# The opening stage of a two-block hybrid network: who computes the modulation, and what else is done there

### What is the reference?

```python
def rmsnorm(x, g):
    return x * lax.rsqrt(jnp.mean(x * x, axis=-1, keepdims=True) + EPS) * g
def modulate(x, g, shift, scale):
    return rmsnorm(x, g) * (1 + scale) + shift
# per layer: 6 modulation vectors of 1024 for latent tokens (c) and for context tokens (c_ctx)
mod_l = silu(c) @ mod_w[layer] + mod_b[layer]          # mod_w: 1024 x 6144
mod_c = silu(c_ctx) @ mod_w[layer] + mod_b[layer]
# first mixer: h = modulate(x, g, shift, scale); h @ even_w_in ; 256 context + 256 latent tokens
...
```

### What was edited?

Of the sixteen modulation blocks ten go to TensorE (blocks 0 to 7, the shift, and 14 and 15) and six to VectorE (8 to 13). The stream is reordered: five pairs of a TensorE and a VectorE block, then the three first product blocks, then the last six modulation blocks. The tokens are loaded ahead of the third block, the columns and one small table behind the tenth. The squares get four buffers instead of two. In the opening stage VectorE also makes the eight norms and the three first low parts, ScalarE the three first high parts. TensorE gets sixteen filler matmuls in the opening stage, and eight instead of 24 behind the barrier. Behind the barrier a subclass `Modulate` only scales, shifts and splits.

```diff
-MOD_PE = 4
-SQUARES_AT = 2
+SCALE_PE = 2
+MOD_PE = list(range(KD)) + list(range(MOD_FIRST - SCALE_PE, MOD_FIRST))
+EARLY = 5
...
-STREAM = spread_among(blocks_of("mod0")[:MOD_PE], blocks_of("mod0")[MOD_PE:MOD_FIRST]) + blocks_of("even_in")[:TOGETHER] \
+STREAM = [k + side for k in range(EARLY) for side in (0, KD)] + blocks_of("even_in")[:TOGETHER] \
+    + [k + side for k in range(EARLY, KD) for side in (0, KD)] \
...
+class Modulate(Normalise):
+    def scalar(self, act):
+        K = self.K
+        act.wait_ge(*self.scaled.at(1))
+        for k in range(KD):
+            for a, b, which in REGIONS:
+                part = self.place[k][:, a:b]
+                ins = act.activation(part, part, ACT.Identity, bias=K.mod[:, 0, k, which:which + 1],
+                                     scale=self.amp[:, which, k:k + 1])
+            ins.then_inc(*self.whole.up())
+            if k != 1:
+                self.high_part(act, max(k - 1, 0))
+        self.high_part(act, KD - 1)
+    def high_part(self, act, k):
+        act.wait_ge(*self.whole.at(k + 1))
+        act.activation(self.parts[k][0], self.place[k], ACT.Copy).then_inc(*self.high.up())
+    def norm(self, dve, k):
+        pass
...
-            self.place([K.take(T - t0) for _ in range(3 if beside else 2)])
+            self.place([K.take(T - t0) for _ in range(3 if beside else 5)])
...
         def _(sync):
             modulator.load(sync)
+            load_weights(K, sync, 2 - RING)
+            sync.dma_start(K.x[:], K.dram["tokens"]).then_inc(*tokens.up(16))
+            load_weights(K, sync, EARLY)
             sync.dma_start(K.cols[:], K.dram["columns"]).then_inc(*loads.up(16))
             sync.dma_start(a2[0:49, :], K.dram["gla_a2"]).then_inc(*loads.up(16))
-            load_weights(K, sync, 0)
-            sync.dma_start(K.x[:], K.dram["tokens"]).then_inc(*tokens.up(16))
-            load_weights(K, sync, MOD_FIRST)
+            load_weights(K, sync, MOD_FIRST + TOGETHER)
...
         def _(act):
...
+            for g in parts:
+                place = PLACE[PRODUCT_BLOCKS[g]]
+                wait_loaded(K, act, place)
+                act.activation(K.w_hi[:, g, :], K.ring[:, place % RING, :], ACT.Copy).then_inc(*K.high_done.up())
...
         def _(pe):
-            for b in on_tensor[:SQUARES_AT]:
-                modulator.sum(pe, b)
+            modulator.sum(pe, on_tensor[0])
             pe.wait_ge(*ones.at(1))
+            for _ in range(16):
+                pe.matmul(K.bank[:, 1, 0:P], K.ones[:], K.ones[:], start=True, stop=True)
             for k in range(KD):
                 sums.add(pe, k)
-            for b in on_tensor[SQUARES_AT:]:
+                if k % 4 == 3:
+                    modulator.sum(pe, on_tensor[1 + k // 4])
+            for b in on_tensor[3:]:
                 modulator.sum(pe, b)
...
         def _(dve):
-            for b in blocks:
+            for b in blocks[:EARLY]:
                 modulator.block(dve, PLACE[b], b)
-            dve.wait_ge(*loads.at(16))
+            dve.wait_ge(*rstd_made.at(1))
+            for k in range(KD):
+                dve.tensor_tensor(rows[k], K.x[:, k, :], f["lf"], ALU.mult)
+                if k < TOGETHER:
+                    dve.wait_ge(K.high_done.sem, k + 1)
+                    dve.tensor_tensor(K.w_lo[:, k, :], K.ring[:, PLACE[PRODUCT_BLOCKS[k]] % RING, :],
+                                      K.w_hi[:, k, :].bitcast(F32), ALU.subtract).then_inc(K.low_done.sem, 1)
+            for b in blocks[EARLY:]:
+                modulator.block(dve, PLACE[b], b)
+            dve.wait_ge(*loads.at(32))
             modulator.end(dve, blocks)
-            modulator.take_sums(dve, MOD_PE)
+            modulator.take_sums(dve)
...
-                 Normalise(K, 0, "mix_g0", (0, 0, 8), rows, rstd=f["lf"]), gla, banks=4, acc_slots=4, fill=24, tail=12)
+                 Modulate(K, 0, "mix_g0", (0, 0, 8), rows, rstd=f["lf"]), gla, banks=4, acc_slots=4, fill=8, tail=12)
```

More of the change, by code:

```diff
@@ L197, in __init__ @@
         self.parts_used = []
-        self.n_product_blocks, self.last_place = 0, MOD_FIRST
+        self.n_product_blocks, self.last_place = 0, MOD_FIRST + TOGETHER
         self.pool = [count(f"stage_signal{i}") for i in range(80)]
@@ L769, in block, with take_sums @@
                                      ALU.mult, ALU.mult, accum_out=K.mod[:, layer, j, c:c + 1]).then_inc(*K.mod_done.up())
-    def take_sums(self, dve, n):
+    def take_sums(self, dve):
         K = self.K
         dve.wait_ge(*K.mod_summed.now())
-        m = K.mod[:, 0, 0:n, :]
-        dve.tensor_tensor(m, K.bank[:, 0, 0:2 * n].rearrange("p (j c) -> p j c", c=2), last(K.col("mod_b0", 0, n), 2),
-                          ALU.add)
+        for a, b in ((0, KD), (MOD_FIRST - SCALE_PE, MOD_FIRST)):
+            m = K.mod[:, 0, a:b, :]
+            dve.tensor_tensor(m, K.bank[:, 0, 2 * a:2 * b].rearrange("p (j c) -> p j c", c=2),
+                              last(K.col("mod_b0", a, b - a), 2), ALU.add)
     def end(self, dve, blocks):
@@ L955, in __init__ @@
         if not first:
-            self.place([K.take(T - t0) for _ in range(3 if beside else 2)])
+            self.place([K.take(T - t0) for _ in range(3 if beside else 5)])
     def place(self, rows):
-        self.sq, self.acc = rows[0:2], rows[-1]
+        self.sq, self.acc = rows[:-1], rows[-1]
+        self.n_sq = len(self.sq)
     def borrow(self, rows, finished):
@@ L968, in square @@
             act.wait_ge(*self.added.at(k - 2))
-        if not self.beside and k >= 2:
-            act.wait_ge(*self.summed.at(k - 1))
+        if not self.beside and k >= self.n_sq:
+            act.wait_ge(*self.summed.at(k - self.n_sq + 1))
         if k == 0:
             act.preload_act_table_set(LOG_EXP)
-        out = self.acc if self.beside and k == 0 else self.sq[k % 2]
+        out = self.acc if self.beside and k == 0 else self.sq[k % self.n_sq]
         act.activation(out, self.K.x[:, k, self.t0:T], ACT.Square).then_inc(*self.squared.up())
@@ L980, in add @@
         pe.wait_ge(*self.squared.at(k + 1))
-        self.total(pe, self.sq[k % 2], k == 0, k == KD - 1).then_inc(*self.summed.up())
+        self.total(pe, self.sq[k % self.n_sq], k == 0, k == KD - 1).then_inc(*self.summed.up())
     def scalar(self, act, item, emptied):
@@ L996, in vector @@
                 dve.wait_ge(*self.added.at(k - 1))
-            dve.tensor_tensor(self.acc, self.acc, self.sq[k % 2], ALU.add).then_inc(*self.added.up())
+            dve.tensor_tensor(self.acc, self.acc, self.sq[k % self.n_sq], ALU.add).then_inc(*self.added.up())
     def tensor(self, pe, item):
@@ L1005, in tensor @@
             pe.wait_ge(*self.squared.at(k + 1))
-            self.total(pe, self.sq[k % 2], False, k == KD - 1)
+            self.total(pe, self.sq[k % self.n_sq], False, k == KD - 1)
 class GainedSums(SumSquares):
@@ L1026, in square @@
             act.preload_act_table_set(LOG_EXP)
-        out, x = self.acc if k == 0 else self.sq[k % 2], K.x[:, k, self.t0:T]
+        out, x = self.acc if k == 0 else self.sq[k % self.n_sq], K.x[:, k, self.t0:T]
         act.activation(out[:, 0:n], x, ACT.Square)
@@ L1117, in begin, with setup @@
         pass
-def setup(K, modulator, f, a2):
+def setup(K, modulator, f, a2, rows):
     nc = K.nc
-    filled, loads, tokens, ones, rooted = K.counts(5)
+    filled, loads, tokens, ones, rooted, rstd_made = K.counts(6)
     sums = SumSquares(K, 0, False)
-    on_tensor, blocks = blocks_of("mod0")[:MOD_PE], blocks_of("mod0")[MOD_PE:MOD_FIRST]
+    on_tensor, blocks = [b for b in STREAM if b in MOD_PE], blocks_of("mod0")[KD:MOD_FIRST - SCALE_PE]
+    parts = range(TOGETHER)
+    for g in parts:
+        K.low_done.up()
+        K.parts_ready.append(K.low_done.now())
+        K.release[PLACE[PRODUCT_BLOCKS[g]]] = K.low_done.now()
     modulator.plan_tensor(on_tensor)
@@ L1162, in _ @@
             act.wait_ge(*sums.summed.at(KD))
-            rsqrt(act, Link(act, rooted), f["lf"], K.sum_squares(0), K.small[:, 0:1], 1.0 / D)
+            rsqrt(act, Link(act, rooted), f["lf"], K.sum_squares(0), K.small[:, 0:1],
+                  1.0 / D).then_inc(*rstd_made.up())
+            for g in parts:
+                place = PLACE[PRODUCT_BLOCKS[g]]
+                wait_loaded(K, act, place)
+                act.activation(K.w_hi[:, g, :], K.ring[:, place % RING, :], ACT.Copy).then_inc(*K.high_done.up())
         @block.tensor
         def _(pe):
-            for b in on_tensor[:SQUARES_AT]:
-                modulator.sum(pe, b)
+            modulator.sum(pe, on_tensor[0])
             pe.wait_ge(*ones.at(1))
+            for _ in range(16):
+                pe.matmul(K.bank[:, 1, 0:P], K.ones[:], K.ones[:], start=True, stop=True)
             for k in range(KD):
                 sums.add(pe, k)
-            for b in on_tensor[SQUARES_AT:]:
+                if k % 4 == 3:
+                    modulator.sum(pe, on_tensor[1 + k // 4])
+            for b in on_tensor[3:]:
```

(12 more changed lines are left out.)

### What did one profiled run look like?

How to read it: one execution, slowest core, us unless ns; L and a number is a source line. 1 busy time by engine, 2 the same in 40 slices (tenths; PEclk the granted TensorE clock), 3 DMA queues, 4 the chain that set the end, 5 groups by cost and what they waited for, 6 DMA issues and landing times. The chain is left out here.

```text
span 1809.7 us, 26476 instructions
## 1 busy us (share of the span) xinstructions
PE 1704.0 (94%) x10222; PEld 1451.9 (80%) x10222; DVE 1344.7 (74%) x2521; ACT 847.5 (47%) x1476; POOL 55.4 (3%) x113
## 2 busy tenths in 40 slices
PE   4899999888999999999999998999998999999997
PEld 3788887576788888877788766988898888989996
DVE  6777874755999999977984577698975555765594
ACT  2623334735445553236554565333344467665541
POOL 0910000000000000000000000000000000000000
PEclk9999999989999999999999999999999999999999
DMA  8343332022222225753453332554455454444542
GB/s 311 123 142 115 133 124 70 1 93 84 102 93 93 94 94 178 242 185 103 159 178 120 123 105 87 188 171 155 152 189 187 143 167 145 129 129 129 152 163 82
DMA packets 70151, 245.90 MB, mean 136 GB/s; under 512 B 7952, under 2 KB 9481, under 8 KB 69769
## 3 DMA queue, kind: packets, MB, share of 16 engines
q1 hardware_dynamic: 68024, 241.52, 40.3%
q10 hardware_dynamic: 2000, 2.69, 0.5%
HBM read 242.80 MB, written 1.11 MB: 135 GB/s over the span
## 5 line engine op out<-in xcount | busy, mean ns | idle before, releaser
L461 PE MATMUL banks<-m,weights_high 128*128 128x256 f32 (+1 forms) x4336 | 1038.0, 332 | 34.0 <-DVE weights_low L497 25.2
L461 PEld LDWEIGHTS banks<-m,weights_high 128*128 128x128 f32 x4336 | 731.0, 190 | 127.0 <-issue 24.7
L461 PE MATMUL banks<-m,weights_low 128*128 128x256 f32 (+1 forms) x2168 | 711.4, 328 | 0.0
L497 DVE TENSOR_TENSOR weights_low<-weight_ring,weights_high 128x1024 fp32r<-128x1024 f32 x293 | 355.6, 1222 | 225.3 <-ACT weights_high L492 224.4
L461 PEld LDWEIGHTS banks<-m,weights_low 128*128 128x128 f32 x2168 | 411.9, 190 | 37.8
L492 ACT ACTIVATE weights_high<-weight_ring 128x1024 fp32r<-128x1024 f32 x293 | 309.1, 1057 | 245.2 <-PE banks L461 166.1
L629 DVE SCALAR_TENSOR_TENSOR m<-m,columns 128x189 f32<-128x189 f32 (+4 forms) x856 | 321.9, 451 | 25.1 <-ACT m L569 24.9
L768 DVE SCALAR_TENSOR_TENSOR m<-weight_ring,m 128x1024 bf16<-128x1024 f32 x184 | 225.0, 1223 | 18.6 <-DMA weight_ring<-in_weights 12.8
L568 ACT ACTIVATE m<-banks,columns 128x512 f32<-128x512 f32 (+1 forms) x120 | 83.2, 693 | 305.0 <-PE banks L461 304.9
L461 PE MATMUL banks<-m,weight_ring 128*128 128x256 f32 x704 | 152.1, 379 | 0.0
L461 PEld LDWEIGHTS banks<-m,weight_ring 128*128 128x128 f32 x704 | 133.7, 190 | 18.1
(11 more groups left out here) (381 smaller groups left out, 1610.0 us busy)
## 6 DMA issues: line engine op xcount, KB each, us to landing
weight_ring<-in_weights SPq DMA_DIRECT2D x433, 512.0 KB, 3.7
m<-entering SPq DMA_DIRECT2D x32, 256.0 KB, 3.2
x<-in_tokens SPq DMA_DIRECT2D x1, 2048.0 KB, 14.4
m<-in_cmp_w SPq DMA_DIRECT2D x1, 2048.0 KB, 7.4
m<-in_cond SPq DMA_DIRECT2D x2, 512.0 KB, 4.6
out<-x ACTq DMA_DIRECT2D x8, 128.0 KB, 1.9
columns<-in_columns SPq DMA_DIRECT2D x1, 633.0 KB
m<-in_rg_w ACTq DMA_DIRECT2D x1, 512.0 KB, 3.5
```

Source lines behind the costliest of these rows:

```text
L461: mm = pe.matmul(out, lhsT, rhs, start=p.start and i == 0, stop=p.stop and i == len(passes) - 1)
L497: dve.tensor_tensor(w_lo[:, g % PARTS, :], K.ring[:, PLACE[PRODUCT_BLOCKS[g]] % RING, :], w_hi[:, g % PARTS, :].bitcast(F32), ALU.subtract ...
```

### How fast was the old version?

| what | value |
|---|---|
| median of 3 runs (lowest to highest) | 1810.59 us (1808.28 to 1813.84) |
| the profiled execution: own time, span | 1811.54 us, 1809.7 us |
| TensorE matmul busy | 1704.0 us, 94% |
| VectorE busy | 1344.7 us, 74% |
| ScalarE busy | 847.5 us, 47% |
| weight block, issue to landing, median | 3.7 us |
| last VectorE operation of the opening stage | starts at 44.64 us, takes 0.16 us |
| first matmul behind the barrier (filler) | 45.11 us |

### What was predicted before the run?

VectorE bounded the old opening stage, a chain of loads the new: barrier about 2.5 us later, 3.8 us gained behind it, net 1.3, made 2 by guessed less waiting; TensorE bounds the products behind. Forecast 1808.6 us, 1803.0 to 1813.5.

### Faster or slower?

The kernel now needs 0.66% more time.

The changed kernel took 1823.53 us (median of 5 runs, 1823.06 to 1828.61) against 1810.59 us (1808.28 to 1815.09) on the same chip. The ratio is 1.0066, with a 95% interval of 1.0048 to 1.0083: slower, outside the range forecast. The profiled execution took 1823.31 us and has a span of 1821.5 us.

The account below looks back on a forecast made before the run.

Parts of the forecast that it names:

- VectorE bounds the old stage, and behind the barrier the first product moves from 7.1 us to about 2.9 us after it: Opening stage: VectorE's twelve blocks end it at 44.8 us; with less work behind the barrier the first product starts sooner.
- The 0.5 us that the forecast took off for products waiting on the scalings: Behind the opening stage's barrier: the scalings lag the products once, by some 0.5 us.
- The gain was added up as 3.8 us: Behind the barrier: first product about 2.9 us after it instead of 7.1, less some 0.5 us of lag, gains 3.8 us.
- That TensorE hands a delay on: Products behind the opening stage: TensorE bounds them, so the net shift of 1.3 us stays.
- The stage becomes a chain through loads, with TensorE's sums releasing ring slots: Opening stage: the five-slot ring also waits on TensorE; tokens near 15 us, VectorE's fifth block near 34, sixth at 46.
- TensorE's last sum ends near 47, with its sums at 1.8 us each: End of the opening stage: after the last loads land at 43 to 45 us, TensorE's sum ends near 47.
- the strongest counter-case: Opening stage: TensorE at low clock for last sums and first products, loads slip 3 us, 1814 us; slower by over 0.3%: 0.10.
- The last two loads are freed by the third low part and land at 43 to 45: Opening stage: the last two loads wait for the third low part, at 39 to 40 us, and land at 43 to 45.
- not 2.5: End of the opening stage: the barrier comes about 2.5 us later than 45.1 us.

### Why was the prediction wrong?

The main cause of the measured loss (1823.53 us against 1810.59) is the clock under the modulation sums on TensorE. Ten sums of two moving columns were made there instead of four; the granted clock fell to 1.2 GHz under them, and the last five took 17.20 us instead of the 9.2 that 1.84 us each would give. The stage ended at 56.6 us instead of 44.8 and the first product started at 60.50 instead of 52.16. With the sums moving 128 columns and filler matmuls in the idle time, the clock stayed at 2.4 GHz, the first product started at 53.42, and the kernel took 1812.59 us beside 1813.50 us of the kernel before. The changed kernel, measured again on another chip, took 1822.68 us beside 1813.46. So of the 8.34 us by which the first product was late, 7.1 were the clock (60.50 against 53.42) and 1.3 the chain of loads (53.42 against 52.16). With two columns and filler matmuls that kept TensorE busy ahead of the last five sums, they began at a granted 1.00 and the clock fell under them: 12.37 us, and 1817.61 us for the kernel. What stays open: the sums of 128 columns also wrote other banks, which no run separates from the width; and the ratio of 1.0066 is worth some 3.6 us more than the 8.34. In the traces the changed kernel's lag grows by as much in the later stages (8.4 to 12.1 us), but that of the kernel with 128 columns and filler grows there too (0.7 to 2.6), and no run ties the growth to the change.

Point by point:

- *VectorE bounds the old stage, and behind the barrier the first product moves from 7.1 us to about 2.9 us after it.* Right. It was 2.9 us (50.54 to 53.42) where the clock was high, and 3.3 us (57.23 to 60.50) in the changed kernel. The 0.5 us that the forecast took off for products waiting on the scalings shows where the clock was held (from the first product to the first wait for a low part 18.69 us against 18.29), and not in the changed kernel (18.28). The gain was added up as 3.8 us; its terms, 7.1 less 2.9 and 0.5, give 3.7. That TensorE hands a delay on held for the next gap (8.33 us late after 8.34).
- *The stage becomes a chain through loads, with TensorE's sums releasing ring slots.* Right up to 39 us. Tokens near 15 us (14.89), VectorE's fifth block done near 34 (34.3), norms and low parts to 43 (43.9), the sixth block to 46 (46.4).
- *TensorE's last sum ends near 47, with its sums at 1.8 us each.* This is the step that failed: the last sum ended at 56.3. It took each sum at 1.8 us, read from two sums of the kernel before that came right behind eight matmuls of 512 columns with the clock at 1.00. In the same trace two sums that had no such work ahead took 3.54 and 3.55 us (the clock column reads 1.00 there too; the recorded clock begins with its first change, at some 31 us of that trace, and ahead of it the durations are the better witness). The last five of the changed kernel came behind 5.58 us of idle time and took 3.44 us each. The two sums in the kernel before:

```profile
12.78 3.54 PE L756 MATMUL banks<-m,weight_ring 128*128 128x2 f32 x16 [12.78 <-DMA weight_ring<-in_weights]
22.79 3.55 PE L756 MATMUL banks<-m,weight_ring 128*128 128x2 f32 x16 [6.47 <-DMA weight_ring<-in_weights]
```

- *As the strongest counter-case, the low clock makes the loads slip by 3 us and gives 1814 us.* The right mechanism, mis-sized. It was worth 7.1 us at the first product (60.50 against 53.42 with the clock held). The counter-case priced only late blocks, not five slow sums in a row. The first products, which it also had at the low clock, began at a granted 1.00.
- *The last two loads are freed by the third low part and land at 43 to 45.* The release was right for the first of them, the landing mis-sized. With the last five sums cut to a quarter, the two loads were issued from 40.65 us and their sums waited for them until 46.83 and 48.12, 6.2 and some 7 us after the issue, where the forecast had 3.7, the median of the whole kernel. The last load also needs the slot of the first of the five sums: in the changed kernel that sum ended near 42.6 (39.13 and 3.44), and the load was issued at 42.71. Even without the clock the barrier would have come 5 us late (its first filler at 50.02, 50.13 and 50.54 in the three kernels with shorter sums, against 45.11), not 2.5, and the 4.2 us gained behind it are eaten up. That is why the kernels with 128 columns and filler, and with a quarter of the last five sums, measured 0.9998 and 0.9991 of the kernel before, neither a gain clear of its interval.

The Trainium skill, "TensorE: Matmul & The Clock Gate", section "What's actually happening", says that the clock follows how busy TensorE has been of late, low when idle and high when busy. For idle time the traces agree (0.58 in the idle stretch of the kernel with 128 columns). By the busy time of the records they do not: 17.20 of 17.30 us busy, at 0.50 throughout; the measurement decides. The same page of the Trainium skill, in "Back-to-back issue gap", says that in a stream of weight loads and matmuls both set the spacing. That agrees: at the high clock a record of two columns took 115 ns (1.84 us by 16), one of 128 columns also 115 ns (5.52 us by 48).

### What carries over to other kernels?

Before work with very few moving columns goes to TensorE, take its duration from a place in the trace where the same clock holds; read the granted clock beside every such row, and price a run of it at 1.2 GHz as well. If each matmul is bound by its weight load, try a wider moving tile: here 128 columns took the time of two at the high clock, and the clock stayed high or came back. When readers of one ring move to another engine, walk the releases slot by slot, and take a block's landing time from a stretch as crowded as this one: the stage ends with the last load that waits for the last release.

### What did the runs show of the hardware that was not expected?

- TensorE can be recorded busy without a gap and be granted 1.2 GHz all the while (80 records of two columns in 17.20 us, and 17.19 us in a second execution). With filler ahead of them it fell from a granted 1.00 under such matmuls without idle time (1.00 in the 3.9 us from 40.1, 0.57 in the 8.4 us after).
- The same matmuls with the two columns repeated to 128 (and written to other banks) held 1.00 where filler had kept TensorE busy; behind 7.81 us of idle time the granted clock read 0.58 from 34 to 39 us, 0.74 from 39 to 44 and 1.00 from 44 to 50, with TensorE at these sums.
- Repeating the two columns by a stride of zero in the moving operand cost nothing that the rows of three sums show (5.52 us by 48 records, 115 ns, as with two columns); a single sum read 1.95 us against 1.84.
- In the kernel that made a quarter of the last five sums, the last two loads of the stage were waited for until 6.2 and some 7 us after their issue, against a median of 3.7 us from issue to landing over the whole kernel before.
